# The last two channel tiles of a depthwise convolution, moved from VectorE to GpSimd

**Profiler page.** How to read it: one execution, slowest core, us unless ns; L and a number is a source line. 1 busy time by engine, 2 the same in 40 slices (tenths; PEclk the granted TensorE clock), 3 DMA queues, 4 the chain that set the end, 5 groups by cost and what they waited for, 6 DMA issues and landing times.

```text
span 1326.0 us, 18358 instructions
## 1 busy us (share of the span) xinstructions
PE 1132.5 (85%) x7535; PEld 435.1 (33%) x7535; DVE 377.9 (28%) x1043; ACT 231.6 (17%) x448; POOL 57.3 (4%) x76
## 2 busy tenths in 40 slices
PE   3899999999979866667999776987869796999996
PEld 1684345444443211112333221322213231333331
DVE  1599946651251111100222110211101120212221
ACT  1200104450112011000122111111101121111220
POOL 2120000037000000000000000000000000000000
PEclk8899999999989788888999878998889898999998
DMA  8969393266579999999999999999999999599997
GB/s 315 332 237 379 127 378 129 92 175 224 200 267 387 424 426 428 426 425 426 426 424 424 425 426 426 424 426 426 425 425 424 426 427 426 235 409 423 421 425 316
DMA packets 69254, 477.57 MB, mean 360 GB/s; under 512 B 6744, under 2 KB 14969, under 8 KB 33358
## 3 DMA queue, kind: packets, MB, share of 16 engines
q1 hardware_dynamic: 66716, 472.66, 87.2%
q0 software_dynamic: 1200, 3.28, 1.0%
q10 hardware_dynamic: 1282, 0.80, 0.2%
HBM read 473.58 MB, written 1.05 MB: 358 GB/s over the span
## 4 chain that ended last, share of the span: by engine, by line
PE 47%; DMA 23%; SPq 18%; DVE 8%; ACT 3%; issue 1%; DVEq 0%
DMA weights<-in_w_down 18%; SPq L430 16%; PE bank L1372 15%; PE bank L1131 8%; PE bank L1399 8%; DVE weights L809 6%; PE bank L1347 4%; DMA weights<-in_w_up 3%; PE bank L1207 2%; PE bank L1266 2%; PE bank L1334 2%; PE bank L1354 1%; PE bank L1121 1%; PE bank L1340 1%; SPq L399 1%; DMA weights<-in_w_in 1%
## 5 line engine op out<-in xcount | busy, mean ns | idle before, releaser
L1372 PE MATMUL bank<-weights,buf_d 128*32 128x512 f32 x3008 | 393.6, 669 | 132.1 <-DMA weights<-in_w_up 132.1
L1372 PEld LDWEIGHTS bank<-weights,buf_d 128*32 128x32 f32 x3008 | 97.3, 117 | 404.1 <-DMA weights<-in_w_up 200.9
L1399 PE MATMUL bank<-weights,buf_d 128*32 128x512 f32 x1504 | 174.5, 597 | 10.0 <-DMA weights<-in_w_down 10.0
L1059 DVE TENSOR_SCALAR u_conv<-bank 128x256 f32<-128x256 f32 x47 | 20.0, 425 | 460.9 <-PE bank L1372 460.9
L690 ACT ACTIVATE u_conv<-u_conv 128x256 f32<-128x256 f32 x47 | 19.6, 416 | 642.6 <-DVE u_conv L1059 642.6
L1347 PE MATMUL bank<-buf_d 64*128 64x512 f32 x384 | 99.6, 638 | 0.9 <-DVE buf_d L1069 0.9
L809 DVE SCALAR_TENSOR_TENSOR weights<-u_conv,weights 128x256 f32<-128x256 f32 x240 | 99.3, 490 | 0.3
L1069 DVE TENSOR_TENSOR buf_d<-bank,u_conv 128x512 f32<-128x512 f32 x47 | 32.5, 692 | 224.9 <-PE bank L1399 224.9
L1131 PE MATMUL bank<-weights,buf_d 128*128 128x512 f32 x192 | 84.9, 604 | 2.3 <-DVE buf_c L842 2.3
L1399 PEld LDWEIGHTS bank<-weights,buf_d 128*32 128x32 f32 x1504 | 42.5, 109 | 106.7 <-issue 81.4
L1334 PE MATMUL bank<-buf_c,u_conv 128*32 128x256 f32 x768 | 60.4, 387 | 1.1 <-DVE u_conv L1028 1.1
(11 more groups left out here) (261 smaller groups left out, 764.3 us busy)
## 6 DMA issues: line engine op xcount, KB each, us to landing
weights<-in_w_up SPq DMA_DIRECT2D x128, 2048.0 KB, 33.7
weights<-in_w_down SPq DMA_DIRECT2D x64, 2048.0 KB, 37.2
weights<-in_w_ada SPq DMA_DIRECT2D x12, 2048.0 KB, 17.2
weights<-in_w_in SPq DMA_DIRECT2D x10, 2048.0 KB, 12.1
weights<-in_w_in SPq DMA_DIRECT2D x8, 1024.0 KB, 11.8
weights<-in_w_conv_out SPq DMA_DIRECT2D x2, 2048.0 KB, 11.7
weights<-in_w_attn_out SPq DMA_DIRECT2D x2, 2048.0 KB, 8.7
weights<-in_w_o SPq DMA_DIRECT2D x2, 2048.0 KB, 11.1
```

The lines of the kernel that those rows point to most:

```text
L1372: ins = t.matmul(UP[SLOTS * g:SLOTS * g + SLOTS, :], xgT[:, r, SLOTS * j:SLOTS * j + SLOTS], w[:, r, NB * g:NB * g + NB], start=False, sto ...
L1399: ins = t.matmul(DOWN[rows, :], actT[:, r, at:at + SLOTS], w[:, g, r, NB * i:NB * i + NB], start=(r == 1 and h == 0 and g == 0), stop=(h = ...
```

**Old kernel.**

- median of three runs: 1326.64 us
- profiled execution: 1327.75 us, span 1326.0 us
- TensorE (PE) busy: 1132.5 us, 85%
- VectorE (DVE) busy: 377.9 us, 28%
- ScalarE (ACT) busy: 231.6 us, 17%
- GpSimd (POOL) busy: 57.3 us, 4%
- taps on VectorE (L809, x240): 99.3 us, mean 490 ns
- mean DMA rate: 360 GB/s

**Computes.**

```python
def conformer_conv(u_glu, conv_w, conv_b, ln_g, ln_b, w_out, b_out):
    a, gt = jnp.split(u_glu, 2, axis=-1)
    u = a * jax.nn.sigmoid(gt)
    u = lax.conv_general_dilated(
        u, conv_w[:, None, :], window_strides=(1,),
        padding=[(CONV_WIDTH - 1, 0)],
        dimension_numbers=('NWC', 'WIO', 'NWC'),
        feature_group_count=D_CONV) + conv_b          # CONV_WIDTH = 31
    u = jax.nn.silu(layer_norm(u, ln_g, ln_b))
    return u @ w_out + b_out

def mixer(...):
    u = h @ w_in                 # columns: conv (a, gate) | q | k | v | branch gates
    y_conv = conformer_conv(u_conv, ...)
    q = partial_rope(rms_norm(q, q_norm_g), cos, sin)
    k = partial_rope(rms_norm(k, k_norm_g), cos, sin)
    y_attn = diff_attention(q, k, v, lam, lam_init, subln_g) @ w_attn_out
    return (g_conv * y_conv + g_attn * y_attn) @ w_o
```

**Modification.** Tiles 6 and 7 go to GpSimd. It waits until both gated tiles have been written, makes tap 0 with the bias, and then for each further tap one product into a scratch tile (`scaled`, in a part of `late` that is free at that time) and one sum into the accumulator. VectorE's calls for pair 3 are taken out. The additions of one channel keep their order.

```diff
+        scaled = late[:, 2 * NB:3 * NB].rearrange("p (a t) -> p a t", a=2)
...
             parts(bias_b, bias_f, bias_f, bias_step, 0)
+
+            for k in (KD - 2, KD - 1):
+                freed_at = CONV_USE + k
+                pool.wait_ge(bank_free[freed_at % 4], freed_at // 4 + 1)
+            taken = 0
+
+            def tap_step(ins):
+                nonlocal taken
+                taken += 1
+                ins.then_inc(pool_tap, 1)
+
+            for k in (KD - 2, KD - 1):
+                g.tensor_scalar(conv_acc[:, k, :], u_conv[:, k, 0:T], convw[:, k, 0:1], cols[:, k:k + 1], ALU.mult, ALU.add)
+            for w in range(1, TAPS):
+                for k in (KD - 2, KD - 1):
+                    if w > 1:
+                        pool.wait_ge(pool_tap, taken)
+                    tap_step(g.tensor_scalar(scaled[:, k % 2, :], u_conv[:, k, w:w + T], convw[:, k, w:w + 1], None, ALU.mult))
+                for k in (KD - 2, KD - 1):
+                    acc = conv_acc[:, k, :]
+                    pool.wait_ge(pool_tap, taken)
+                    ins = g.tensor_tensor(acc, acc, scaled[:, k % 2, :], ALU.add)
+                    if w < TAPS - 1:
+                        tap_step(ins)
+                    else:
+                        ins.then_inc(conv_done, 1)
...
                 if i == 0:
                     conv(2, 16, TAPS)
-                if i >= 3:
-                    conv(3, 4 * (i - 3), 4 * (i - 2))
             ada_row(1)
...
                 v.tensor_scalar(smax[:, par, :], smax[:, par, :], -(HD ** -0.5), None, ALU.mult).then_inc(s_max, 1)
-                if h < 2:
-                    conv(3, (20, 26)[h], (26, TAPS)[h])
                 dve.wait_ge(exp_done, 4 * h + 4)
```

More of the change, by code:

```diff
@@ L230, in build @@
         bank_free = [sem(f"bank_free{i}") for i in range(4)]
-        glu_sig, qk_ready, rope_ready, rope_arg = (sem(n) for n in ("glu_sig", "qk_ready", "rope_ready", "rope_arg"))
+        glu_sig, qk_ready, rope_ready, rope_arg, pool_tap = (
+            sem(n) for n in ("glu_sig", "qk_ready", "rope_ready", "rope_arg", "pool_tap"))
         act_step, dve_step, x_ssq = sem("act_step"), sem("dve_step"), sem("x_ssq")
```

**Effect.** Slower: a run takes 1.3% more time than it did.

After the change the kernel takes 1344.32 us (median of 4 runs, 1339.33 to 1345.47), beside 1326.92 us before in the same series (median of 4 runs, the other three from 1326.07 to 1327.2). One of those four took 1391.85 us, an execution in a slower state that is left out of the ratio, which goes by means: 1.0126 times the time of before, 95% interval 1.0093 to 1.0159. It is slower by 17 us. The profiled execution took 1343.25 us, with a span of 1341.2 us, 15.2 us more than the span before.

What follows compares the result with a forecast made beforehand. VectorE was taken to set the pace from 112 to 142 us, TensorE from 142 to 200. With no gain from the removal and a mixture nearer alternating engines, 1326.6 + 19 = 1346 us, range 1326 to 1374.

Steps and rivals of the forecast that it cites:

- Nothing gained by the removal: 62 taps taken from VectorE, some 25 us, all after 151 us beside a TensorE that set the end: counted as no gain.
- Engines that alternate in the bursts: VectorE's two 30-tap bursts, 112 to 142 us: each of 60 taps takes about 0.75 us instead of 0.40, 21 us more.
- the row beside it: Two equal 30-tap bursts before the change: 11.96 us, and 14.50 us with four short GpSimd instructions, about 0.64 us lost each.
- the two engines exclude each other: Inferred from a GpSimd cast issued into the first burst, which took 8.99 us and ended only as the burst did.
- The duration on GpSimd: 62 products at 0.5 us and 60 sums at 0.75 us, with gaps some 83 us, from 111 to near 195 us.
- The bursts that shut GpSimd out: Alternative for 112 to 142 us: the 21 us vanish, GpSimd works about 140 to 230 us, channel sum waits up to 10.
- the strongest other side: Bursts shut GpSimd out, it catches up, lighter VectorE lets the norm begin earlier: 1323 us; chance of faster 0.08.
- its own 83 us of work: Estimated total for GpSimd's 62 products and 60 sums on the moved tiles, gaps included.
- the two cases: Engines alternating in the bursts, 21 us more, or bursts shutting GpSimd out, channel sum up to 10 us late; mixed to 19.
- the first case alone: The engines alternate in both bursts from 112 to 142 us, 21 us more, which the rest of the kernel inherits.

**Why the prediction was right, and what in it was off.**

**The outcome.** The forecast was 1346 us, slower, from 1326 to 1374; the kernel went from 1326.92 to 1344.32 us.

**The main cause.** The two engines get in each other's way when GpSimd reads SBUF while VectorE runs taps that take two inputs from SBUF, and GpSimd's taps were started just where VectorE set the pace. The two bursts of 30 taps took 18.56 and 18.93 us instead of 11.96 and 12.09; the eviction behind the second one, for which TensorE waits, came 14.27 us late, and the experts 15.31 us late. Three runs isolate it. With GpSimd busy over the same stretch, but on fills that read nothing, the bursts took 11.95 and 12.09 us and the kernel 1327.03 us. With one tile instead of two on GpSimd, from 111 us on, the kernel took 1343.88 us; with the same tile started at 141 us, when both bursts were over, 1326.94 us.

**Nothing gained by the removal: right.** The prediction counted nothing for the taps taken from VectorE, as they stood beside a TensorE that set the end. With those taps on no engine at all the kernel took 1327.94 us beside 1327.25 before, ratio 1.0007 (0.9997 to 1.0016).

**Engines that alternate in the bursts: right, its size too large.** It priced a tap at 0.75 us instead of 0.40, 21 us over both bursts. The taps came every 0.62 us, and both bursts together grew by 13.44 us. How it came to 0.35 us for each tap, the prediction does not work out; the row beside it is a burst that lost about 0.64 us to each of four GpSimd instructions on 512 elements. On 256 elements a product holds VectorE up by 0.22 us and a sum by 0.47, and each product lets two taps through. So "the two engines exclude each other" was too strong. The steps between the bursts, which the sum left out, cost 1.33 us more.

**The duration on GpSimd: wrong for the products.** Sums were put at 0.75 us and took 0.74. Products were put at 0.5 us, from casts, and took 0.98 (0.92 without disturbance). So GpSimd ended at 225.93 us instead of 195, without harm only because VectorE's channel sum had itself moved from 223.04 to 237.38.

**The bursts that shut GpSimd out: a real behaviour, and no way out.** The prediction gave it part of the weight, and named 1323 us as the strongest other side. In the change it did not occur: GpSimd's first read began at 110.98 us, ahead of all of VectorE's taps on this pair of tiles (the first, a `tensor_scalar`, at 111.26, the first with two inputs at 111.91), and from then on the engines took turns. With GpSimd's start moved into the burst, it was shut out for 8.12 us and that burst kept its 11.96 us, but the second burst took 18.95 us, GpSimd ended at 238.50 us, the channel sum waited 6.17 us for it, and the kernel took 1346.31 us. The prediction had put that end at about 230 us, though its own 83 us of work from 140 us on make 223. It mixed the two cases to 19 us, and that this lies near the measured 17 us is luck in part: what happened was the first case alone, with a smaller size.

**What stays open.** Of the 17 us, the profiled execution has 14.3 at TensorE's wait and one more shortly ahead of the experts: the four matmuls that carry the second token tile into the expert accumulators took 3.49 us instead of 1.96, at a mean granted clock of 0.59 (of the two levels mostly 1.2 GHz, not 2.4) from 392.3 to 396.1 us. TensorE had been busy 4.73 of the 5.5 us ahead of them, and why the clock fell there is not shown; with the taps on no engine the same four took 3.55 us, so it does not need the work on GpSimd. The remaining 2 us lie between the profiled executions and the medians of the timed runs, which spread over 6 us after the change. A part of them may be TensorE's clock behind its long wait, which the two profiles side by side hide. The 48 matmuls behind the wait took 22.64 us, at a granted clock of 0.70 in their first 6 us; in the profiled execution before they took 22.56 us, at 0.72. But in the three other kernels with a wait of 2.3 to 2.6 us (the taps on no engine, fills only, one tile late) they took 20.87 us, and in the three others with a wait of 10.68 to 17.97 us from 22.74 to 23.51. So the long wait seems to cost some 2 us behind it as well; no run isolates this. That a GpSimd already under way keeps its turn at the start of the next burst is what all four traces with such a burst show, and not explained.

**What to carry to other kernels.**

Before work goes to GpSimd, look at what VectorE does at that time, not at how idle GpSimd is: if VectorE sets the pace with instructions that read two operands from SBUF, even half of the work moved costs the full price (1343.88 us), and the same work some 30 us later, beside a TensorE that sets the end, costs nothing (1326.94 us). And before work is taken off an engine, see whether any of it lies on the path; here it didn't, so that the move could only lose.

**What the runs showed of the hardware.**

- About a microsecond in GpSimd's start decides which engine gives way. With its first read at 110.98 us, 0.28 us ahead of VectorE's two `tensor_scalar` taps, the burst behind them took 18.56 us. With its first read at 112.34 us, behind 0.5 us of filling and 0.26 us behind those taps, GpSimd waited 12.69 us and the burst took 11.96, although VectorE's first two-input tap came only at 112.72. The Trainium skill, "SBUF — State Buffer", section "Who interferes with whom", says that the order of issue decides who blocks. The traces agree if the `tensor_scalar` taps ahead of a burst count as its start, which no run isolates. The Trainium skill, "SBUF — State Buffer", section "Summary: rules for kernel authors", has the second of the two to issue fully blocked until the first finishes. Here the measurement differs, and it decides: two taps got through beside a product of 0.98 us, one held up by 0.22 us, so that the whole recorded length of a GpSimd instruction is not lost.
- Not every VectorE instruction suffers beside GpSimd. The q/k eviction, with one operand from PSUM and one from SBUF, took 0.69 us before and after, and the reduction ahead of it 0.67 instead of 0.68. But the `tensor_scalar` of the attention, with a single SBUF tensor of 128x256, took 0.81 us instead of 0.34 beside GpSimd's last sum (from 225.27 us), so that two inputs are not the only condition.
- On GpSimd the first tap, with product and bias in one instruction, took 0.55 us, a plain product of the same shape 0.92, both undisturbed. They differ in the second operation, in the offset of the input and in where they write; which of these it is was not tried.
